# Output norm and residual: two VectorE passes per block instead of one VectorE pass and one GpSimd add

**Profiler page.** The page is one execution under the profiler, slowest core; times in us unless marked ns, Lnnn a source line. Parts: engine busy times, 40 slices in busy tenths (PEclk is TensorE's granted clock), DMA queues, the critical chain, the costliest instruction groups (busy, mean ns, idle before and its releaser), DMA issues.

```text
span 1338.9 us, 18619 instructions; the slowest of 8 cores (1327.3 to 1338.9 us)
## 1 busy us (share of the span) xinstructions
PE 1032.9 (77%) x6056; PEld 512.4 (38%) x6056; DVE 856.4 (64%) x1104; ACT 631.7 (47%) x847; POOL 489.4 (37%) x458
## 2 busy tenths in 40 slices
PE   1667584597798879897789778878889779977964
PEld 1534152352345334442345234433454234423421
DVE  1267829757795568657764679467955777477712
ACT  3454330554456533754355445554465436544411
POOL 2100014124454352535253445344343526252435
PEclk9968685698899979998899899998999889988998
DMA  7950003113403132304222340224140421133005
GB/s 177 211 158 1 0 1 63 46 65 126 142 14 129 64 134 72 111 20 154 95 64 79 118 150 8 104 81 148 40 142 19 155 95 63 48 126 126 1 23 198
DMA packets 36063, 119.53 MB, mean 89 GB/s; under 512 B 4928, under 2 KB 7168, under 8 KB 35968
## 3 DMA queue, kind: packets, MB, share of 16 engines
q1 hardware_dynamic: 30928, 106.20, 23.6%
q10 hardware_dynamic: 2304, 8.39, 2.4%
q0 software_dynamic: 2736, 3.74, 1.8%
HBM read 88.50 MB, written 33.55 MB: 91 GB/s over the span
## 4 chain that ended last, share of the span: by engine, by line
DVE 35%; PE 33%; issue 13%; POOL 10%; ACT 5%; DMA 1%; SPq 1%; DVEq 1%; POOLq 0%; ACTq 0%
PE ps_all L1198 14%; POOL late L1059 5%; DVE late L767 5%; PE ps_all L1192 4%; DVE late L768 4%; PE ps_all L1177 4%; DVE late L781 4%; DVE SA L802 3%; DVE late L654 3%; PE ps_all L1364 3%; DVE yaT L791 3%; DVE late L802 3%; DVE late L770 2%; POOL st_out L1053 2%; PE ps_all L1166 2%
## 5 line engine op out<-in xcount | busy, mean ns | idle before, releaser
L1198 PE MATMUL ps_all<-hT,wi 128*128 128x512 bf16 x1664 | 398.6, 399 | 0.1
L1364 PE MATMUL ps_all<-late,Gt 128*128 128x512 bf16 x1024 | 258.6, 403 | 52.0 <-DVE late L781 48.7
L1198 PEld LDWEIGHTS ps_all<-hT,wi 128*128 128x128 bf16 x1664 | 165.5, 102 | 206.6 <-issue 40.5
L1059 POOL TENSOR_TENSOR late<-late 128x1024 f32<-128x1024 f32 x64 | 160.3, 2505 | 144.2 <-DVE late L781 120.8
L1364 PEld LDWEIGHTS ps_all<-late,Gt 128*128 128x128 bf16 x1024 | 98.4, 102 | 189.3 <-issue 95.5
L781 DVE SCALAR_TENSOR_TENSOR late<-ps_all,st_out,gpost 128x1024 f32<-128x1024 f32 x64 | 82.1, 1284 | 122.7 <-POOL st_out L1053 122.2
L697 DVE TENSOR_SCALAR hb<-xn,st_in 128x1024 bf16<-128x1024 f32 x72 | 74.7, 1040 | 69.7 <-POOL st_in L1038 54.5
L1071 POOL TENSOR_TENSOR Gt<-yaT,PT 128x1024 bf16<-128x1024 bf16 x16 | 37.3, 2330 | 223.6 <-ACT PT L479 223.6
L1177 PE MATMUL ps_all<-wi,hT 128*128 128x384 bf16 x512 | 100.2, 341 | 21.3 <-DVE Um L702 12.9
L1035 POOL TENSOR_SCALAR st_in<-st_in 128x1 f32<-128x1 f32 x72 | 26.3, 366 | 211.1 <-ACT late L388 133.5
L424 ACT ACTIVATE PT<-ps_all 128x1024 bf16<-128x1024 f32 x64 | 65.3, 1020 | 73.8 <-PE ps_all L1301 73.7
(11 more groups left out here) (131 smaller groups left out, 1634.3 us busy)
## 6 DMA issues: line engine op xcount, KB each, us to landing
xn<-x SPq DMA_DIRECT2D x64, 512.0 KB, 4.2
late<-x SPq DMA_DIRECT2D x64, 512.0 KB, 3.6
out<-late SPq DMA_DIRECT2D x64, 512.0 KB, 2.7
Gt<-w_in ACTq DMA_DIRECT2D x16, 512.0 KB, 7.8
xn<-mem SPq DMA_DIRECT2D x8, 512.0 KB, 5.2
late<-w_out POOLq DMA_DIRECT2D x8, 256.0 KB, 9.0
wkv<-w_kv POOLq DMA_DIRECT2D x8, 128.0 KB, 10.8
wg<-w_glu POOLq DMA_DIRECT2D x3, 192.0 KB, 24.7
```

Of the source, the lines that this page charges most:

```text
L1059: e.tensor_tensor(out=xr[j % 2].v(), in0=xr[j % 2].v(), in1=t1f.v(), op=ALU.add).then_inc(o_add.sem, 1)
L1198: ins = e.matmul(bank.v([[1, 512]], off=512 * h), lhsT=wi.v([[1, 128]], off=dc * 2048 + col), rhs=hT.v([[1, 512]], off=dc * 1024 + 512 * h ...
L1364: ins = e.matmul(bank.v([[1, 512]], off=512 * h), lhsT=Gt.v([[1, 128]], off=c * 1024 + j * 128), rhs=wo.v([[1, 512]], off=c * 1024 + 512 * ...
```

**Starting point.**

- median of 3 runs: 1338.63 us (1338.3 to 1345.45)
- profiled execution: 1340.43 us, span 1338.9 us
- spans of the cores: 1327.3 to 1338.9 us
- busy PE, DVE, ACT, POOL: 1032.9, 856.4, 631.7, 489.4 us
- chain that ended last: DVE 35%, PE 33%, issue 13%, POOL 10%, ACT 5%
- of it POOL L1059 (residual add): 5%
- last eight output blocks: from 1288.86 us to the end of the span
- residual load, store: issue to landing: 3.6 us, 2.7 us (medians)

**Computes.**

```python
    h = rmsnorm(x, g_pre[i])
    proj = h @ w_in[i]
    val, gate = proj[..., :MIX_W], proj[..., MIX_W:]
    y_pool = pool_mixer(u_pool, w_pool[i], pool_scale[i])
    y_ssm = s5_mixer(u_ssm, ...)              # diagonal state space, scan over time
    y_att = memory_attention(q, mem, g_mem[i], w_kv[i])
    y = jnp.concatenate([y_pool, y_ssm, y_att], axis=-1) * jax.nn.silu(gate)
    out = y @ w_out[i]
    x = x + rmsnorm(out, g_post[i])           # out * rsqrt(mean(out^2) + eps) * g_post + x
```

**Change tried.** VectorE now does two passes per block: `out_scale` multiplies the PSUM block by `g_post` into `t1f` and signals `o_n`, waiting only for ACT's square; `out_add` multiplies by 1/rms and adds the residual in `xr`. GpSimd keeps `out_row` and loses `residual`. ACT's square of block j waits for `out_add` of block j-2.

```diff
             def out_square(n, j):
                 e.wait_ge(omm.sem, omm.at(n, j))
                 if j >= 2:
-                    e.wait_ge(o_n.sem, o_n.at(n, j - 2))
+                    e.wait_ge(o_add.sem, o_add.at(n, j - 2))
...
-            def out_norm(n, j):
-                e.wait_ge(o_r.sem, o_r.at(n, j))
+            def out_scale(n, j):
+                e.wait_ge(o_sq.sem, o_sq.at(n, j))
                 if j > 0:
                     e.wait_ge(o_add.sem, o_add.at(n, j - 1))
                 elif n > 0:
                     e.wait_ge(o_add.sem, o_add.at(n - 1, 7))
-                e.scalar_tensor_tensor(out=t1f.v(), in0=(pB if j % 2 else pA).v(),
-                                       scalar=st_out.v([[1, 1]], off=4 * (j % 2) + 2), in1=gpost.v(), op0=ALU.mult,
-                                       op1=ALU.mult).then_inc(o_n.sem, 1)
+                e.tensor_tensor(out=t1f.v(), in0=(pB if j % 2 else pA).v(), in1=gpost.v(),
+                                op=ALU.mult).then_inc(o_n.sem, 1)
+
+            def out_add(n, j):
+                e.wait_ge(o_r.sem, o_r.at(n, j))
+                e.wait_ge(o_n.sem, o_n.at(n, j))
+                e.wait_ge(xr_ld[j % 2].sem, xr_ld[j % 2].at(n, j))
+                e.scalar_tensor_tensor(out=xr[j % 2].v(), in0=t1f.v(), scalar=st_out.v([[1, 1]], off=4 * (j % 2) + 2),
+                                       in1=xr[j % 2].v(), op0=ALU.mult, op1=ALU.add).then_inc(o_add.sem, 1)
...
                 rotate_in(n, 0)
-                out_norm(n - 1, 0)
+                out_scale(n - 1, 0)
                 scans(n, 0)
-                out_norm(n - 1, 1)
+                out_add(n - 1, 0)
+                out_scale(n - 1, 1)
                 att_scale(n, 0)
+                out_add(n - 1, 1)
+                out_scale(n - 1, 2)
                 rotate_out(n, 0)
-                out_norm(n - 1, 2)
-                out_norm(n - 1, 3)
+                out_add(n - 1, 2)
+                out_scale(n - 1, 3)
                 att_scale(n, 1)
+                out_add(n - 1, 3)
                 carry_in(n, 1)
+                out_scale(n - 1, 4)
                 rotate_in(n, 1)
-                out_norm(n - 1, 4)
+                out_add(n - 1, 4)
+                out_scale(n - 1, 5)
                 scans(n, 1)
-                out_norm(n - 1, 5)
+                out_add(n - 1, 5)
                 att_scale(n, 2)
+                out_scale(n - 1, 6)
                 rotate_out(n, 1)
-                out_norm(n - 1, 6)
+                out_add(n - 1, 6)
                 att_scale(n, 3)
-                out_norm(n - 1, 7)
+                out_scale(n - 1, 7)
                 carry_in(n, 2)
+                out_add(n - 1, 7)
                 window_sum(n, 0)
...
             for j in range(8):
-                out_norm(N - 1, j)
+                out_scale(N - 1, j)
+                out_add(N - 1, j)
...
-            def residual(n, j):
-                e.wait_ge(o_n.sem, o_n.at(n, j))
-                e.wait_ge(xr_ld[j % 2].sem, xr_ld[j % 2].at(n, j))
-                e.tensor_tensor(out=xr[j % 2].v(), in0=xr[j % 2].v(), in1=t1f.v(), op=ALU.add).then_inc(o_add.sem, 1)
...
                 for j in range(8):
                     out_row(n - 1, j)
-                    residual(n - 1, j)
...
             for j in range(8):
                 out_row(N - 1, j)
-                residual(N - 1, j)
```

**Effect.** Slower: a run takes 0.88% more time than it did.

The changed kernel took 1352.73 us (median of 6 runs) against 1338.47 us for the kernel before (6 runs), a ratio of 1.0088 with a 95% interval of 1.0055 to 1.0120. Two of the six runs of the changed kernel, 1421.82 and 1427.32 us, had one die at a lower clock and are not in the ratio; the median of the other four is 1350.43 us, 12.0 us above the kernel before, and the text goes on with this number. The profiled execution took 1349.38 us, its cores 1335.9 to 1347.8 us (before: 1327.3 to 1338.9 us).

A forecast was written before the change was run, and what follows sets the result against it. It took GpSimd's residual-add loop to bound the last output stage and VectorE's in-order list the seven middle ones. 1338.6 - 10 (last stage) + 2 (middle stages) gave about 1330.5 us, range 1322 to 1338.

The forecast's parts named there:

- 10 us gained in the last output stage: Last eight output blocks: first add near 1298.2, last near 1326, store landed near 1329 instead of 1338.9 us.
- 2 us lost in the seven middle ones: Middle output stages: 0 to 0.8 us per tile more at the last attention scaling, about 2 us over seven tiles.
- The middle stages' gain: Middle stages: GpSimd's add leaves the chain, first half gains about 4 us; VectorE's slowdowns beside the adds, some 7 us, return.
- some 7 us of slowdown per tile: Middle stages: VectorE regains two scans per tile at 2.36 instead of 4.46 us, and about 3 us in rotations.
- The failed step in the middle: Second half of a middle stage: loses the first half's 4 us, as block 4's scale awaits its square ahead of the rotation.
- The failed step in the last stage: Last output stage: residual buffers bind instead of GpSimd's loop, at 4.1 us per block, for about 10 us saved.
- two blocks take about 8.2 us: Last stage, residual buffer round: store 1315.74, next load 1318.62, about 4 us to landing, 1.3 us add; 4.1 us per block.
- The loop through GpSimd of 5 us per block: Last stage before the change: 2.35 us add, GpSimd's small ops, VectorE's 1.28 us pass; 4.98 us against TensorE's 3.61 us.
- The other side: Slower, chance 0.08: VectorE's added pass fully in the middle stages' chain, 2.5 us per tile, 17 against 10 gained, 1346 us.

**Why the prediction was wrong.**

Forecast was 1330.5 us, faster by 0.6%: 10 us gained in the last output stage, 2 us lost in the seven middle ones. The changed kernel took 1350.4 us (median of four runs), 12.0 us more than before, a ratio of 1.0088 (1.0055 to 1.0120). Both terms failed: the last stage gained 1.3 us, and the middle ones lost 12.9 us.

**The main cause of the loss: one pass in the wrong place of VectorE's list.** The scale pass of output block 4 was put ahead of the second rotation into the state space. VectorE works its list in order and stood idle 4.88 us there for ScalarE's square of block 4; the rotation started 8.8 us after the attention scaling instead of 2.8 us, and TensorE's attention values, which need the PSUM area that the rotation reads, waited 4.18 us for it. The stretch from the second to the third attention scaling grew from 16.4 to 23.0 us per tile, 46 us over seven tiles, more than the 33 us that the two stretches ahead of it gained. With that single pass moved behind the rotation, and all the added work kept, the stretch took 17.5 us and the kernel 1315.7 us instead of 1350.4 us, 0.978 (0.971 to 0.986) of the time before.

**The middle stages' gain was seen rightly.** GpSimd's add left the chain and VectorE's other instructions were no longer slowed: two scans took 2.34 us instead of 4.46 us. The estimate was some 7 us of slowdown per tile; over the kernel VectorE got some 49 us back, 7.0 us for each of the seven tiles. The first half of a stage gained 4.7 us, against about 4 forecast. The Trainium skill ("SBUF — State Buffer", "Who interferes with whom") says that a VectorE instruction with two SBUF inputs contends with a GpSimd instruction that reads SBUF; the trace agrees, as these scans read two SBUF operands and took about 4.46 us in each of the fourteen pairs that ran beside an add and about 2.35 us in the ten others, and the add took 3.08 us beside them and 2.34 us by itself.

**The failed step in the middle** is the size of the loss in the second half of a stage: it was to lose the 4 us that the first half gains, plus 0 to 0.8 us, because the scale of block 4 waits for its square ahead of the rotation. The mechanism was named and its size was too small: the second half lost 6.6 us, the net was 1.8 us per tile or 12.9 us in all instead of 2. The forecast gives no working for its loss and has no term for slower matmuls. But behind TensorE's wait of 4.18 us, four matmuls took 1.87 us instead of 1.02 and the next sixteen 4.34 instead of 3.62, with a granted clock of 0.52 in the first 3.3 us (the level of 1.2 GHz) against 1.00 before (2.4 GHz). On all cores and in all seven tiles these twenty matmuls took 6.0 to 6.2 us instead of 4.48, 1.7 us more per tile, which is nearly the whole net loss. With the pass moved they were back at 1.02 and 3.62 us. The Trainium skill ("TensorE: Matmul & The Clock Gate", "What's actually happening") says that the clock is gated by how busy TensorE has been; the trace agrees, with the reduced granted clock right behind the long wait.

**The failed step in the last stage** is "two blocks take about 8.2 us", put together from 2.9 us from a store to the next load into its buffer, about 4 us until that load has landed and 1.3 us for the add. On the slowest core the same round took 12.5 us (stores at 1315.55 and 1328.03): 5.8 us until the load was issued, 4.7 us until it had landed, 1.3 us for the add, and 0.6 us until the store left. The term that was missed most is the first. SyncE has one list: the load of block j+2 waits for store j to land, and store j+1 stands behind it. In the kernel before, GpSimd's slow add spaced the store 2.1 us behind a load, and on its slowest core it landed 2.7 to 3.1 us after its issue. With the faster adds the store left 0.4 us behind the load and landed 4.8 to 5.8 us after its issue, so load and store took a round of 5.4 to 6.2 us per block, not 4.1. The loop through GpSimd of 5 us per block had hidden how long the transfers take side by side. The last eight blocks gained 1.3 us where 10 were forecast. With the residuals of the last tile loaded ahead, the stretch from first scale to last add took 27.0 us instead of 39.1 us, TensorE ran without a gap, and the kernel took 1338.9 us, 11.6 us less. With the old form in the last stage alone the kernel took 1351.9 us, 1.5 us more than with the change throughout, which is within the scatter of the runs.

**The other side was named with the wrong mechanism.** The forecast gave slower a chance of 0.08, by the second VectorE pass standing in the chain, 2.5 us per tile. That pass does cost: with the adds of the middle stages cut to 16 of 1024 columns the kernel took 1318.5 us, about 4.1 us less per tile. But the third stretch stayed at 20.5 us, and with the full passes and only the order mended the kernel was faster still. In that order a middle stage took 58.7 us against 62.0 us before the change, with every added pass in it.

**What stays open.** In the round of 6 us in the last stage, whether the store lands late because it shares the transfer engines with the load, or because its packets stand behind the load's in SyncE's queue, was not told apart; no run put the stores on another queue. Without any load beside them the stores landed in 2.6 to 2.8 us. No run held the clock up with the pass left in its place, so that the 1.7 us per tile of slower matmuls are read from the trace and not tested by themselves.

**What to carry to other kernels.**

When a pass moves to the front of an in-order engine's list to release a buffer sooner, ask for each place what it waits for and who stands behind it: a pass that waits 5 us for another engine delays everything behind it, and here its place cost more than the pass itself. When the slowest link of a loop is taken out, price the next loop by its own resources, with the shared issue list in one line and the transfers at the spacing that they will then have, not at the times of the slower loop. Follow a new wait of TensorE to the matmuls behind it: they may run at a lower clock. And when two forms of a stage end on different engines, compare them to the end of the last store: VectorE's own part of the last stage grew by 2.3 us while the stage got 1.3 us shorter.

**What the runs showed of the hardware.**

- A 512 KB store issued 2.1 us after a 512 KB load landed in 2.7 to 3.1 us (slowest core of the kernel before); issued 0.4 us after it, in 4.8 to 5.8 us (all cores of the changed kernel); with no load beside it, in 2.6 to 2.8 us. A load and a store per block moved 177 GB/s in the loop of 6 us and 208 GB/s in the loop of 5 us, both at a DMA share of 0.61.
- After a wait of 3.7 to 4.2 us, twenty matmuls of 512 columns took 6.0 to 6.2 us instead of 4.48 us, on all cores and in all seven tiles; the granted clock was 0.52 in the first 3.3 us of one such stretch and 1.00 behind it.
- A VectorE multiplication of a 128x1024 fp32 block out of PSUM took 1.225 us, scaling and adding in SBUF 1.276 us, while GpSimd's add of the same size took 2.34 us by itself and 3.08 us beside VectorE's scans.
